# Two-part decay table and earlier differential transposes in a two-block transformer kernel

**Profiler page.** How to read it: one execution, slowest core, us unless ns; L and a number is a source line. 1 busy time by engine, 2 the same in 40 slices (tenths; PEclk the granted TensorE clock), 3 DMA queues, 4 the chain that set the end, 5 groups by cost and what they waited for, 6 DMA issues and landing times.

```text
span 1708.4 us, 22047 instructions
## 1 busy us (share of the span) xinstructions
PE 1695.7 (99%) x8308; PEld 1375.7 (81%) x8308; DVE 1022.7 (60%) x1479; ACT 839.8 (49%) x1101; POOL 108.9 (6%) x141
## 2 busy tenths in 40 slices
PE   8999999999999999999999999999999999999999
PEld 6888887788888888878778888888888787788887
DVE  6444756754556454769866545554547698665454
ACT  5434556643445343566664434443435666644342
POOL 2000200200003000101011000030001010110000
PEclk9999999999999999999999999999999999999999
DMA  8554542455456545534434554565455344345542
GB/s 299 182 207 176 175 164 101 160 198 197 172 197 229 197 176 193 192 106 155 140 128 171 194 197 172 197 229 197 174 194 191 106 155 141 128 171 194 197 172 99
DMA packets 69805, 299.87 MB, mean 176 GB/s; under 512 B 5408, under 2 KB 7680, under 8 KB 44512
## 3 DMA queue, kind: packets, MB, share of 16 engines
q1 hardware_dynamic: 66752, 291.52, 48.3%
q0 software_dynamic: 2688, 7.19, 1.4%
q10 hardware_dynamic: 288, 0.10, 0.0%
HBM read 297.74 MB, written 1.05 MB: 175 GB/s over the span
## 4 chain that ended last, share of the span: by engine, by line
PE 98%; DVE 1%; ACT 0%; DMA 0%; issue 0%; POOL 0%; ACTq 0%
PE ps L547 13%; PE ps L545 13%; PE ps L546 13%; PE ps L609 9%; PE ps L611 9%; PE ps L610 9%; PE ps L818 6%; PE ps L820 6%; PE ps L819 6%; PE ps L566 2%; PE ps L567 2%; PE ps L593 2%; PE ps L908 1%; PE ps L986 1%; PE ps L353 1%; PE ps L569 1%
## 5 line engine op out<-in xcount | busy, mean ns | idle before, releaser
L260 DVE TENSOR_TENSOR w_lo<-raw,w_hi 128x2048 fp32r<-128x2048 f32 x275 | 625.1, 2291 | 216.7 <-ACT w_hi L253 216.4
L253 ACT ACTIVATE w_hi<-raw 128x2048 fp32r<-128x2048 f32 x275 | 520.5, 1913 | 59.7 <-PE ps L820 32.5
L545 PE MATMUL ps<-w_hi,aT_hi 128*128 128x512 f32 x960 | 379.4, 395 | 0.0
L547 PE MATMUL ps<-w_hi,aT_lo 128*128 128x512 f32 x960 | 374.6, 390 | 0.0
L546 PE MATMUL ps<-w_lo,aT_hi 128*128 128x512 f32 x960 | 373.9, 389 | 0.0
L703 ACT ACTIVATE tmp<-ps,stats 128x256 f32<-128x256 f32 x132 | 62.6, 474 | 579.0 <-PE ps L547 568.7
L746 DVE TENSOR_TENSOR tmp<-tmp,ps 128x256 f32<-128x256 f32 x132 | 55.6, 422 | 337.4 <-ACT tmp L703 337.2
L609 PE MATMUL ps<-w_hi,act_hi 128*128 128x512 f32 x576 | 226.7, 394 | 0.1
L611 PE MATMUL ps<-w_hi,act_lo 128*128 128x512 f32 x576 | 224.4, 390 | 0.0
L610 PE MATMUL ps<-w_lo,act_hi 128*128 128x512 f32 x576 | 224.3, 389 | 0.0
L547 PEld LDWEIGHTS ps<-w_hi,aT_lo 128*128 128x128 f32 x960 | 180.1, 188 | 38.4
(11 more groups left out here) (293 smaller groups left out, 1604.8 us busy)
## 6 DMA issues: line engine op xcount, KB each, us to landing
raw<-in_ffn_units SPq DMA_DIRECT2D x197, 1024.0 KB, 4.9
raw<-in_w_in SPq DMA_DIRECT2D x34, 1024.0 KB, 5.1
raw<-in_w_gate SPq DMA_DIRECT2D x24, 1024.0 KB, 5.0
raw<-in_w_out SPq DMA_DIRECT2D x12, 1024.0 KB, 5.0
qk_t<-in_nsa_cmp_w POOLq DMA_DIRECT2D x8, 512.0 KB, 5.5
raw<-in_w_br_b SPq DMA_DIRECT2D x4, 1024.0 KB, 5.0
raw<-in_w_br_a SPq DMA_DIRECT2D x2, 1024.0 KB, 5.0
raw<-in_w_br_c SPq DMA_DIRECT2D x2, 1024.0 KB, 6.0
```

The lines of the kernel that those rows point to most:

```text
L253: nc.scalar.activation(w_hi[w][:, :], raw[k][:, :], ACT.Copy).then_inc(hi_ready, 1)
L260: nc.vector.tensor_tensor(w_lo[w][:, :], raw[k][:, :], w_hi[w][:, :].bitcast(F32), ALU.subtract)\
L545: nc.tensor.matmul(dst, aT_hi[:, a, toks], hi[:, k, :], start=a == 0, stop=False)
L547: last = nc.tensor.matmul(dst, aT_lo[:, a, toks], hi[:, k, :], start=False, stop=a == KC - 1)
```

**Starting point.**

| what | value |
|---|---|
| time, median of 3 runs | 1711.9 us |
| profiled execution, its own time | 1710.58 us |
| its span | 1708.4 us |
| TensorE matmul busy | 1695.7 us (99% of the span) |
| TensorE weight load busy | 1375.7 us (81%) |
| VectorE busy | 1022.7 us (60%) |
| ScalarE busy | 839.8 us (49%) |
| chain that ended last, share of TensorE | 98% |
| granted TensorE clock, all 40 slices | 9 tenths or more |

**Reference program.**

```python
def token_mixer(h, ...):
    fq, fk, fv, fgate, dq, dk, dv = jnp.split(h @ w_in, IN_SPLITS, axis=-1)
    log_f = jax.nn.log_sigmoid(fgate + fox_forget_b)          # 256 tokens x 8 heads
    c = jnp.cumsum(log_f, axis=1).transpose(0, 2, 1)
    fox_o = causal_block_attention(fq, fk, fv, c)             # logits += c[t] - c[s]
    ...
    a1 = causal_block_attention(q1, k1, v)                    # 4 differential heads
    a2 = causal_block_attention(q2, k2, v)
    diff_o = rms_norm(a1 - lam * a2, subln_g) * (1.0 - lam_init)
    return jnp.concatenate([fox_o, diff_o], axis=-1) @ w_out
```

**Patch.** The log of the forget gate is split into a high and a low fp32r part by two more VectorE operations. They are written into the tiles that held the split gate weights. ScalarE copies the table of ones (128 x 256) once into an fp32r tile that only the second mixer uses otherwise. Instead of two fp32 matmuls per head (256 and 128 columns), TensorE does four fp32r matmuls per head: high and low with 256 columns, and high and low with 128.

The transposes of the first two differential heads move from behind output row tile (1,1) into its middle, between its two column halves, and ScalarE's high split of those heads moves ahead of its finishing of head 2.

```diff
+        logf_hi, logf_lo = (w[:, 0:NT * FH].rearrange("p (t h) -> p t h", t=NT) for w in (forget_hi, forget_lo))
+        sums_table = oT_hi[:, 0, :]
...
             pe.wait_ge(sem("logf_ready"), 1)
-            cumsum_ones = consts[:, place["cumsum"][0]:place["cumsum"][0] + S]
+            pe.wait_ge(sem("sums_table_ready"), 1)
             for h in range(FH):
-                nc.tensor.matmul(c_psum[:, h, :], log_f[:, 0, h:h + 1].broadcast_to([P, P]), cumsum_ones,
-                                 start=True, stop=False)
-                last = nc.tensor.matmul(c_psum[:, h, P:S], log_f[:, 1, h:h + 1].broadcast_to([P, P]),
-                                        const("cumsum"), start=False, stop=True)
+                for t in range(NT):
+                    for w, part in enumerate((logf_hi, logf_lo)):
+                        last = nc.tensor.matmul(c_psum[:, h, t * P:S], part[:, t, h:h + 1].broadcast_to([P, P]),
+                                                sums_table[:, 0:S - t * P], start=(t, w) == (0, 0), stop=True,
+                                                skip_group_check=True)
             last.then_inc(sem("decay_psum"), 1)
...
-            rows(1, 1, between=lambda: dif_pt_of(pe, DH - 1)).then_inc(unit_used, 1)
-            pe_sub_transposes(pe, 0)
+
+            def inside():
+                dif_pt_of(pe, DH - 1)
+                pe_sub_transposes(pe, 0)
+            rows(1, 1, between=inside).then_inc(unit_used, 1)
             dif_pv_of(pe, DH - 1)
...
+            nc.scalar.activation(sums_table, consts[:, place["cumsum"][0]:place["cumsum"][0] + S], ACT.Copy)\
+                .then_inc(sem("sums_table_ready"), 1)
             act.wait_ge(sem("gate_abs_ready"), 1)
...
+                if i > DH:
+                    act_sub_hi(act, 0)
                 if i >= 3:
                     dif_finish(act, i - 3)
...
-            act_sub_hi(act, 0)
             dif_finish(act, DH - 1)
...
-            nc.vector.scalar_tensor_tensor(log_f, gate_z, 0.0, gate_e, ALU.min, ALU.subtract)\
-                .then_inc(sem("logf_ready"), 1)
+            chain(nc.vector.scalar_tensor_tensor(log_f, gate_z, 0.0, gate_e, ALU.min, ALU.subtract))
+            chain.wait()
+            chain(nc.vector.tensor_copy(logf_hi, log_f))
+            chain.wait()
+            nc.vector.tensor_tensor(logf_lo, log_f, logf_hi.bitcast(F32), ALU.subtract).then_inc(sem("logf_ready"), 1)
```

**Estimate beforehand.** TensorE, busy for 99% of the span, was taken to bound the kernel. Savings of 1.5 us (table) and 0.5 us (transposes) summed to 2.0 us, giving 1709.9 us, range 1708.7 to 1711.5 us.

**After the run.** New time over old: 0.9986, so close to no change.

The changed kernel takes 1708.49 us (median of 20 runs, 1708.11 to 1709.8); the kernel before takes 1710.78 us (median of 20 runs, 1710.28 to 1712.09). The ratio is 0.9986, with a 95% interval from 0.9980 to 0.9992: faster by 2.3 us, by the medians, and within 0.2%. The profiled execution spans 1706.3 us, against 1708.4 us before.

A forecast was written before the change was run, and what follows sets the result against it.

The forecast's parts named there:

- TensorE's queue is the bound, and what is saved there reaches the end: At the decay table and the mixer's end: TensorE, busy for 99% of the span, passes its savings to the end.
- The table saves 1.5 us: Decay table on TensorE: a head costs 0.46 us, the table 3.7 instead of 5.15 us; 2.3 us saved at the lower bound.
- The strong way to the slow side: Decay table: weight loads for 32 short matmuls don't hide, 0.28 us each; table 9.0 us, time 1715.3 us.
- the milder one: Decay table: fp32r at 128 columns costs as much as fp32, leaving about 1711.5 us.
- The transposes save 0.5 us: Mixer's end: TensorE's 0.90 us wait for the low split goes; 0.4 us returns waiting for ScalarE's finishing of head 2.

**Why the prediction missed by a little.**

The forecast was 1709.9 us, in a range from 1708.7 to 1711.5 us, and no move beyond 0.2%. The kernel came out at 1708.49 us, 0.2 us under the range, with a ratio of 0.9986 (0.9980 to 0.9992) and so within 0.2%. The main cause of the gain is the decay table: its stretch on TensorE went from 5.15 to 3.61 us, and with the new table alone the kernel took 1709.36 us against 1710.89 us, 1.53 us less. Moving the transposes shortened the end of the mixer by 0.64 us: from the first matmul of output row tile (1,1) to the first of (2,0) it was 5.36 us and is 4.72 us. The mechanism was as forecast; the starting time and one size were off. Of the 1.4 us between forecast and measurement, 1.1 us are the starting time and 0.3 us the saving, which was put at 2.0 us and came out at 2.3 us.

**TensorE's queue is the bound, and what is saved there reaches the end.** That held. The stretches between and behind the two places kept their lengths within 0.1 us, the operations added on VectorE and ScalarE ended 2.1 us or more before the table began, and the two parts, tried singly, gave 1.53 and 0.67 us against 2.29 us together.

**The table saves 1.5 us.** That held: 1.54 us. The prediction put a head at 0.46 us, because each short matmul needs its own weights; measured is 3.61 us for eight, 0.45 us each. The runs bear out the reason too. With 64 weight columns instead of 128, which leaves half of the table uncomputed, the 32 matmuls took 2.82 us; with 16 x 128 more moving columns and the full weights, 3.73 us. So one 128 x 128 fp32r weight load per 0.113 us (3.61 us by 32) sets the pace. The gain therefore lies in the matmuls of 256 columns, where 0.43 us of a head became about 0.23 us, two steps of the loads. Those of 128 columns, which can step by 0.06 us, gain nothing: two steps of the loads, 0.23 us, stand where the fp32 pair took 0.21 us. The Trainium skill, "TensorE: Matmul & The Clock Gate", section "LDWEIGHTS (loading the stationary operand)", has a load's time in ns as its columns divided by 1.2, an estimate of 107 ns for 128 columns and 53 ns for 64. The runs agree for 128 columns to within 6%; for 64 they show only that a load takes no longer than the 0.06 us step.

**The strong way to the slow side, weight loads that don't hide at 0.28 us each, and the milder one, fp32r at 128 columns as dear as fp32.** Neither came. The loads overlap one another and the matmuls: their records last 0.19 us but start 0.11 us apart. Fp32r at 128 columns steps by 0.06 us with weights of 64 columns and by 0.113 us at the pace of full loads, against 0.21 us for the two records of one fp32 matmul. The Trainium skill, "FP8 and Floating Point Precision", section "TensorE Precision Notes", has true fp32 as four passes through the array. At 256 columns the two fp32 records took 0.43 us against 0.12 us for one fp32r matmul, 3.6 times as long, which is near it.

**The transposes save 0.5 us: a wait of 0.90 us goes, 0.4 us comes back.** The direction and the new wait were right, the saving was too small: 0.64 us. The step that failed is the difference of the two waits. The 0.90 us are the idle time that the trace gives, counted from the end of the record before (307.25 + 0.39 us). By start times the same wait was longer: the last pair of the differential product began at 307.25 us, and such a pair lasts 0.15 us to the next start (306.37 to 306.52 in the kernel after), so TensorE stood from 307.40 to 308.53, 1.13 us. The new wait, before the last differential product, runs by start times from about 305.42 (305.19 and a step of 0.23) to 305.86, 0.44 us; by the record it is 0.26 us. By records the difference is 0.90 - 0.26 = 0.64 us, by starts 1.13 - 0.44 = 0.69 us, and both fit the measured 0.64 us. The prediction took the old wait by the record, and its 0.4 us for the new one fits the size by starts, so the difference came out too small. That the wait comes from ScalarE's new order, as the prediction put it, is only half of it: with ScalarE's order of before and the transposes still moved, the stretch was 4.70 us against 4.72, and TensorE waited for the low split instead (0.24 us by the record, about 0.47 us by starts). ScalarE has both the split and the finishing to do in that time, and the order only decides which one TensorE waits for.

**The starting time and the range.** This is the step by which the range missed. The 2.0 us were taken off 1711.9 us, the median of three runs; over 20 runs the kernel before has a median of 1710.78 us, 1.1 us lower. The same sum from there gives 1708.8 us, 0.3 us from the measured time. The profiled execution's own time, 1710.58 us, stood in the table of before and hinted that three runs between 1710.95 and 1712.09 us could lie high by 1 us. The range reached down only 1.2 us from the forecast, most of which the starting time used up; its upper part was spent on the case that fp32r costs as much as fp32 at 128 columns.

**What to carry to other kernels.**

When plain fp32 matmuls become split fp32r matmuls, price them by the larger of two rates: the moving columns, and one weight load per matmul (here 0.113 us for 128 x 128). In this table the two rates were level at 256 columns, 0.12 us a step, and at 128 columns the load ruled, so there loads have to be counted and not columns. When one wait on TensorE goes and another comes, measure both in the same way, either by the idle times of the records or by the starts of neighbouring instructions. When a forecast gain (here 2.0 us) isn't far above the spread of the few runs that give the starting time (here 1.1 us), widen the range by that spread.

**What was not expected of the hardware.**

- A weight-load record of 0.19 us isn't its cost: such loads started every 0.11 to 0.12 us, and loads of 64 columns, 0.13 to 0.14 us by the record, came down to 0.06 us from start to start.
- The even pace of the loads doesn't show in the starts of the matmuls: from the second head on, the second matmul of a head starts 0.17 us after the first, and the last, of 128 columns, only 0.06 us after the one before it. With 64 weight columns the steps are an even 0.12 and 0.06 us, so the 0.17 us is no cost of beginning a new head.
